# Modulation sums of a decoder layer: which tiles VectorE takes and which TensorE takes

## The edit

VectorE sums all sixteen tiles of the first step, in the order in which the buffers land (0 to 7, 12 to 15, 8 to 11), and tiles 0 to 13 in later steps. TensorE keeps tiles 14 and 15 of later steps: eight direct matmuls instead of sixteen, none in the first step. The waits before a load follow the new counts; buffer 3 is loaded again after the fourteenth sum of the step before. In the step with j = 1 the low parts of h come after the second accumulation instead of the fourth.

```diff
--- before.py
+++ after.py
@@ -74,7 +74,7 @@
 T_SB = {0: 0, 1: 512, 3: 896, 2: 1024}
 P_SB = {3: 0, 2: 512, 1: 896, 0: 1152}
 ACW = 256
-FIRST_DVE = 12
+FIRST_DVE = 14
 ADA_STEPS = 128
 CMP_AT = (2, 6)
 
@@ -332,6 +332,13 @@
 
         UF = NH
 
+        def sums_before(j):
+
+            return KT + FIRST_DVE * (j - 1) if j else 0
+
+        def tiles_of(j):
+            return FIRST_DVE if j else KT
+
         def await_tile(eng, g, t):
 
             if t < 3:
@@ -380,12 +387,12 @@
             ada_p = A["ada_w"][0].rearrange("(k p) n -> p k n", p=P)
             for j in range(GCH):
                 for s in (0, 1, 3, 2):
-                    if j >= 1 and s < 3:
-
-                        sp.wait_ge(first_acc, FIRST_DVE * (j - 1) + 4 * (s + 1))
-                    elif j >= 1:
-
-                        sp.wait_ge(first_pe, j)
+                    if j >= 1:
+
+                        sp.wait_ge(first_acc, sums_before(j - 1) + min(4 * ((0, 1, 3, 2)[s] if j == 1 else s) + 4, tiles_of(j - 1)))
+                        if s == 3 and j >= 2:
+
+                            sp.wait_ge(first_pe, j - 1)
                     for comp in range(2):
                         c0 = D * comp + ACW * j
                         sp.dma_start(ada_first[s][:, :, comp, :], ada_p[:, 4 * s:4 * s + 4, c0:c0 + ACW]
@@ -590,13 +597,16 @@
 
             def first_groups():
 
+                nd = KT - FIRST_DVE
+
                 def direct(j, ns):
 
                     for i in ns:
-                        n, kk = i // 4, i % 4
-                        last = mm(PS[:, 7 if j else 5, n:n + 1], ada_first[3][:, kk, n // 2, P * (n % 2):P * (n % 2 + 1)],
-                                  silu_c[:, FIRST_DVE + kk:FIRST_DVE + kk + 1], start=kk == 0, stop=kk == 3)
-                    if 15 in ns:
+                        n, kk = i // nd, i % nd
+                        k = FIRST_DVE + kk
+                        last = mm(PS[:, 7, n:n + 1], ada_first[3][:, k % 4, n // 2, P * (n % 2):P * (n % 2 + 1)],
+                                  silu_c[:, k:k + 1], start=kk == 0, stop=kk == nd - 1)
+                    if 4 * nd - 1 in ns:
                         last.then_inc(first_pe, 1)
 
                 def sums(j, ns):
@@ -609,11 +619,8 @@
                     if 3 in ns:
                         last.then_inc(mod_pe, 1)
 
-                pe.wait_ge(first_in[3], 32)
-                pe.wait_ge(silu_done, 1)
                 pe.wait_ge(bank_free[5], 1)
-                direct(0, range(16))
-                pe.wait_ge(first_acc, FIRST_DVE)
+                pe.wait_ge(first_acc, sums_before(1))
                 sums(0, range(4))
                 for j in range(GCH):
                     more = j < GCH - 1
@@ -638,7 +645,7 @@
                                     else:
                                         pe.wait_ge(part_out, j)
                                 i = CK * (t - 1) + kk
-                                direct(j + 1, range(16 * i // 6, 16 * (i + 1) // 6))
+                                direct(j + 1, range(4 * nd * i // 6, 4 * nd * (i + 1) // 6))
                     pe.wait_ge(w_lo, 2 * j + 2)
                     for t in range(3):
                         b = 4 + t
@@ -653,7 +660,7 @@
                                 last.then_inc(tile_done, 1)
                             if more and t == 0:
                                 if kk == 0:
-                                    pe.wait_ge(first_acc, FIRST_DVE * (j + 2))
+                                    pe.wait_ge(first_acc, sums_before(j + 2))
                                 sums(j + 1, (2 * kk, 2 * kk + 1))
 
                     pe.wait_ge(mod_ready, min(j + 2, GCH))
@@ -1331,9 +1338,10 @@
                 ks = slice(CK * j, CK * (j + 1))
                 at_j = mod[:, 0:2, ks]
                 b = 7 if j else 5
-                then(v.tensor_tensor(at_j, PS[:, b, 0:2 * CK].rearrange("p (c k) -> p c k", c=2),
-                                     adab[:, 0:2 * KT].rearrange("p (c k) -> p c k", c=2)[:, :, ks], ALU.add))
-                v.tensor_tensor(at_j, PS[:, b, 2 * CK:4 * CK].rearrange("p (c k) -> p c k", c=2), at_j,
+                bias = adab[:, 0:2 * KT].rearrange("p (c k) -> p c k", c=2)[:, :, ks]
+                if j:
+                    then(v.tensor_tensor(at_j, PS[:, b, 0:2 * CK].rearrange("p (c k) -> p c k", c=2), bias, ALU.add))
+                v.tensor_tensor(at_j, PS[:, b, 2 * CK:4 * CK].rearrange("p (c k) -> p c k", c=2), at_j if j else bias,
                                 ALU.add).then_inc(mod_ready, 1)
                 dve.wait_ge(mod_ready, j + 1)
                 then(v.scalar_tensor_tensor(out=mod[:, 1, ks], in0=mod[:, 1, ks], scalar=1.0,
@@ -1348,7 +1356,7 @@
             for j in range(GCH):
                 if j >= 1:
                     lo(2 * j - 2)
-                for k in range(FIRST_DVE):
+                for i, k in enumerate(range(FIRST_DVE) if j else (*range(8), *range(12, 16), *range(8, 12))):
                     if k % 4 == 0:
                         dve.wait_ge(first_in[k // 4], 32 * (j + 1))
                     part = acc_first[:, 2 * (j % 2) + k % 2, :]
@@ -1356,10 +1364,10 @@
                     if k < 2:
                         v.tensor_scalar(part, src, silu_c[:, k:k + 1], None, ALU.mult).then_inc(first_acc, 1)
                     else:
-                        dve.wait_ge(first_acc, FIRST_DVE * j + k - 1)
+                        dve.wait_ge(first_acc, sums_before(j) + i - 1)
                         v.scalar_tensor_tensor(out=part, in0=src, scalar=silu_c[:, k:k + 1], in1=part,
                                                op0=ALU.mult, op1=ALU.add).then_inc(first_acc, 1)
-                    if k == 7 and j == 0:
+                    if i == 11 and j == 0:
 
                         dve.wait_ge(rb_pe, 1)
                         v.tensor_copy(ssf[:, :], PS[:, 7, :]).then_inc(bank_free[7], 1)
@@ -1367,7 +1375,7 @@
                     if j >= 1:
                         if k == 1:
                             modulation(j - 1)
-                        if k == 3:
+                        if k == (3 if j > 1 else 1):
                             h_low(2 * j - 2)
                             h_low(2 * j - 1)
                         if k == 8:
```

## What the kernel has to compute

```python
mod = (jax.nn.silu(c) @ ada_w[layer] + ada_b[layer])[:, None, :]   # 2048 x 12288, f32
sh1, sc1, g1, sh2, sc2, g2 = jnp.split(mod, N_MOD, axis=-1)
h = rms_norm(x, norm1_gain[layer]) * (1 + sc1) + sh1
proj = h @ w_in[layer]
...
x = x + g1 * (y @ w_out[layer])
h2 = rms_norm(x, norm2_gain[layer]) * (1 + sc2) + sh2
ffn = (jax.nn.silu(h2 @ ffn_w_gate[layer]) * (h2 @ ffn_w_up[layer])) @ ffn_w_down[layer]
x = x + g2 * ffn
```

## Baseline

| | |
|---|---|
| time, median of 3 runs | 2447.77 us (2445.94 to 2450.39) |
| profiled execution | 2444.67 us, span 2443.0 us |
| busy, whole span | PE 98%, PEld 80%, DVE 47%, ACT 28% |
| busy, 100 to 120 us | PE 19.42, DVE 16.49 of 20 us |
| DMA, 100 to 120 us | share 0.94, 314 GB/s |
| granted clock, 20 to 40 / 40 to 60 / 100 to 120 us | 0.77 / 0.72 / 1.00 |
| three projection matmuls at full clock (chain, at 50.31 us) | 0.64 us |

### Profiler output for the unedited kernel

One profiled execution on the slowest core, in us unless ns is written; L12 is line 12 of the kernel. 1 busy time (PEld: TensorE's weight loads), 2 busy tenths in 40 slices (PEclk: granted clock), 3 DMA queues, 4 the chain that ended last, 5 costly groups with the idle time before them and its releaser, 6 DMA issues.

```text
span 2443.0 us, 27766 instructions
## 1 busy us (share of the span) xinstructions
PE 2392.8 (98%) x10955; PEld 1960.2 (80%) x10955; DVE 1139.4 (47%) x1531; ACT 684.4 (28%) x987; POOL 82.4 (3%) x80
## 2 busy tenths in 40 slices
PE   6999999999999999999999999999999999999998
PEld 5887787888876788788888888888888888888887
DVE  4876976586767333523333333323342333333334
ACT  3234324234146322422221222121222222222212
POOL 0001100021001000000000000000000000000000
PEclk8999999999999999999999999999999999999999
DMA  9986681777630332233223322233223322333233
GB/s 311 302 284 215 231 304 51 251 247 251 192 104 18 122 111 95 78 98 101 94 94 95 101 95 94 95 99 99 94 94 96 101 94 94 95 101 96 94 95 104
DMA packets 177998, 329.42 MB, mean 135 GB/s; under 512 B 14457, under 2 KB 59999, under 8 KB 176776
## 3 DMA queue, kind: packets, MB, share of 16 engines
q1 hardware_dynamic: 177928, 328.47, 40.8%
HBM read 320.02 MB, written 11.03 MB: 136 GB/s over the span
## 4 chain that ended last, share of the span: by engine, by line
PE 92%; DVE 3%; issue 1%; ACT 1%; DMA 1%; SPq 0%; ACTq 0%; DVEq 0%
PE PS L580 26%; PE PS L581 26%; PE PS L582 26%; PE PS L744 2%; PE PS L720 2%; PE PS L587 2%; PE PS L588 2%; PE PS L589 2%; PE PS L597 1%; PE PS L735 1%; PE PS L606 1%; PE PS L865 1%; DVE acc_first L1360 1%; DMA stage<-in_w_in 0%; DVE acc L1400 0%
## 5 line engine op out<-in xcount | busy, mean ns | idle before, releaser
L580 PE MATMUL PS<-hhi,whi 128*128 128x512 f32 x2176 | 855.9, 393 | 12.9 <-DVE hlo L1315 4.2
L582 PE MATMUL PS<-hhi,wlo 128*128 128x512 f32 x2176 | 848.3, 390 | 0.0
L581 PE MATMUL PS<-hlo,whi 128*128 128x512 f32 x2176 | 848.3, 390 | 0.0
L1387 DVE TENSOR_TENSOR wlo<-stage,whi 128x1024 fp32r<-128x1024 f32 x240 | 294.2, 1226 | 860.5 <-ACT whi L1041 860.5
L1041 ACT ACTIVATE whi<-stage 128x1024 fp32r<-128x1024 f32 x240 | 254.6, 1061 | 1007.3 <-PE PS L582 1007.3
L580 PEld LDWEIGHTS PS<-hhi,whi 128*128 128x128 f32 x2176 | 409.7, 188 | 102.2 <-issue 12.1
L582 PEld LDWEIGHTS PS<-hhi,wlo 128*128 128x128 f32 x2176 | 409.4, 188 | 85.8
L581 PEld LDWEIGHTS PS<-hlo,whi 128*128 128x128 f32 x2176 | 409.6, 188 | 82.9 <-issue 0.7
L1310 DVE TENSOR_TENSOR wlo<-stage,whi 128x1024 fp32r<-128x1024 f32 x144 | 183.1, 1272 | 294.2 <-ACT whi L1035 294.2
L1035 ACT ACTIVATE whi<-stage 128x1024 fp32r<-128x1024 f32 x144 | 152.7, 1062 | 505.5 <-PE PS L582 390.5
L580 PE MATMUL PS<-ghi,whi 128*128 128x512 f32 x704 | 274.0, 389 | 1.5 <-DVE xT L1725 1.5
(11 more groups left out here) (243 smaller groups left out, 1467.9 us busy)
## 6 DMA issues: line engine op xcount, KB each, us to landing
ada_ring<-in_ada_w SPq DMA_DIRECT2D x128, 512.0 KB, 4.9
stage<-in_ffn_w_gate SPq DMA_DIRECT2D x88, 512.0 KB, 3.4
stage<-in_ffn_w_up SPq DMA_DIRECT2D x88, 512.0 KB, 3.5
stage<-in_ffn_w_down SPq DMA_DIRECT2D x88, 512.0 KB, 3.6
stage<-in_w_in SPq DMA_DIRECT2D x80, 512.0 KB, 6.3
ada_first<-in_ada_w SPq DMA_DIRECT2D x64, 512.0 KB, 5.5
stage<-in_w_out SPq DMA_DIRECT2D x32, 512.0 KB, 3.7
xnat<-in_x SPq DMA_DIRECT2D x4, 1024.0 KB, 7.8
```

The lines of the kernel that those rows point to most:

```text
L580: mm(PS[:, b, :], whi[:, slot, kk, cols], rhi, start=start, stop=False)
L581: mm(PS[:, b, :], whi[:, slot, kk, cols], rlo, start=False, stop=False)
L582: return mm(PS[:, b, :], wlo[:, slot, kk, cols], rhi, start=False, stop=stop)
L1387: v.tensor_tensor(wlo[:, j % NW, :, :], stage[:, j % NSTAGE, :, :], whi[:, j % NW, :, :].bitcast(F32), ALU.subtract).then_inc(w_lo, 1)
```

## A guess before measuring

A once-per-step loop between TensorE and VectorE was taken as the bound. Later steps 7 us, first step 4.6 us and low parts 1.3 us made 13 us, of which 12 was kept: 2436 us, range 2429 to 2443.

## On the chip

About level: a run takes 0.48% less time than it did.

The changed kernel takes 2434.46 us (median of 6 runs, 2429.28 to 2436.97) against 2446.32 us in the same runs for the kernel before (6 runs, 2443.03 to 2450.39). The ratio is 0.9952, 95% interval 0.9941 to 0.9963: 11.9 us faster.

A forecast was written before the change was run, and what follows sets the result against it.

The forecast's parts named there:

- The first step, 4.6 us: Start of the stage: VectorE finishes sixteen tiles near 33.3 us, so TensorE's first sums begin 4.6 us sooner.
- The low parts of h taken earlier, 1.3 us: Step with j = 1: taking the low parts of h before two accumulations gives another 1.3 us.
- The later steps, 15.9 us each and 7 us in all: TensorE-VectorE loop: TensorE gives back 1.9 us a step, VectorE becomes the limit; 1.2 us gained in six steps.
- The price of a direct matmul, 0.24 us: TensorE's part of the loop: three projections with three direct matmuls 1.37 us, projections alone 0.64 us, so 0.24 us each.
- Transfers as a limit close by: Loads of each later step: 5.24 MB at 314 GB/s and a share of 0.94, 15.7 us at a full share.
- The other side, a step of 18 us from late landings of the last buffer: Last buffer's load awaits VectorE's fourteenth sum: steps about 18 us, kernel 2452 us; chance of slower by over 0.2%: 0.04.

## Review

### Why the prediction was right, and where its terms were not

The prediction said 2436 us, 12 us faster, with a range of 2429 to 2443. Measured were 2434.46 us, 11.9 us faster.

**Main cause.** The kernel became faster because one-column matmuls of TensorE left the loop between TensorE and VectorE that sets the pace of the first 170 us, and VectorE had idle time to take the tiles over. Putting the TensorE work back by doing each of the eight remaining direct matmuls twice, with loads, waits and VectorE's sums unchanged, brought the step from 15.75 us back to 17.1 us and left the kernel only 5.3 us faster than before (2439.46 us against 2444.73 in the same runs) instead of 11.9. The other part is the start: with only the first step changed the kernel took 2439.31 us against 2446.52, and with only the later steps changed 2438.09.

**The first step, 4.6 us: right.** The prediction saw that TensorE's sums waited behind thirty-two instructions of direct matmuls, 6.96 us and nearly all of it at half clock, while VectorE had been idle before. Most of that idle time was a wait of 4.20 us for TensorE, ahead of a copy that the change moved behind the tiles; 1.17 us was a wait for a landing. The first h1t moved from 41.94 to 37.35 us, 4.59 us: TensorE's sums began 4.39 us sooner, and VectorE has one small addition less ahead of h1t.

**The low parts of h taken earlier, 1.3 us: not borne out in the changed kernel.** The projections did start 1.1 us sooner (39.79 us, and 40.86 us with the move undone), but in the step that follows TensorE idled 1.78 us for VectorE's fourteenth sum, and that had waited for a landing at 46.05 us. With the move undone the kernel took 2433.92 us, no more than 2434.46, though runs that spread over 8 us cannot show 1.3 us. The step that failed was to take an earlier start as a gain without asking what TensorE waits for next.

What shortened the step after the first h1t, from 19.20 to 17.74 us, the prediction did not count. Before, TensorE ran the first of that step's projections at half clock for 5.6 us, from 45.49 us to about 51; after, for about 3.2 us, from 39.79 us to about 43. With only the first step changed TensorE did not wait for the sums in this step, and it fell to 17.21 us: 1.1 us is the shorter way from h1t to the projections (2.44 us against 3.55), and the rest, 0.9 us, is about what the shorter stretch at half clock gives, 0.8 us (an estimate: 3.8 us of it from 40.11 us on, 1.8 us less than before, at 0.43 us a matmul instead of 0.23). So there the early low parts did pay.

**The later steps, 15.9 us each and 7 us in all: the mechanism right, the terms off both ways.** The prediction let TensorE give back 1.9 us a step, spent VectorE's 2.8 us of idle time on two accumulations, and called VectorE the new limit. Clean steps were 15.75 us, with VectorE busy throughout but for 0.76 us. Its neighbours in the trace:

```profile
133.32 1.23 DVE L1317 TENSOR_TENSOR wlo<-stage,whi 128x1024 fp32r<-128x1024 f32 x1
134.46 0.88 DVE L1365 TENSOR_SCALAR acc_first<-ada_first,silu_c 128x512 f32<-128x512 f32 x2
136.09 0.17 DVE L1343 TENSOR_TENSOR mod<-PS,adab 128x4 f32<-128x4 f32 x1 [0.76 <-PE PS L616]
...
145.72 3.39 DVE L1368 SCALAR_TENSOR_TENSOR acc_first<-ada_first,silu_c,acc_first 128x512 f32<-128x512 f32 x5
149.07 1.22 DVE L1317 TENSOR_TENSOR wlo<-stage,whi 128x1024 fp32r<-128x1024 f32 x1
```

From 133.32 to 149.07 is one step, and there is one idle time in it, the wait for TensorE's sums. Three of the six steps were longer, 17.33, 16.47 and 16.24 us, each with a spell at half clock, and the one of 16.47 with a wait of 0.64 us for a landing besides. So the six took 97.35 us against 102.66 before, a gain of 5.3 us where 7 were counted and six clean steps would have given 8.2.

**The price of a direct matmul, 0.24 us: close, but from a misread line.** The 0.64 us that the prediction subtracts as the time of three projection matmuls at full clock is the piece of a single matmul in the chain, at 50.31 us, where the clock was still rising (granted clock 0.50 from 48 to 50 us, 0.73 from 50 to 52). That place in TensorE's timeline, and three matmuls in a row at full clock:

```profile
50.17 0.77 PE L580 MATMUL PS<-hhi,whi 128*128 128x512 f32 x1
50.75 0.56 PE L581 MATMUL PS<-hlo,whi 128*128 128x512 f32 x1
51.14 0.40 PE L582 MATMUL PS<-hhi,wlo 128*128 128x512 f32 x1
...
61.15 0.40 PE L580 MATMUL PS<-hhi,whi 128*128 128x512 f32 x1
61.39 0.39 PE L581 MATMUL PS<-hlo,whi 128*128 128x512 f32 x1
61.61 0.39 PE L582 MATMUL PS<-hhi,wlo 128*128 128x512 f32 x1
61.84 0.40 PE L580 MATMUL PS<-hhi,whi 128*128 128x512 f32 x1
```

Three at full clock take 0.69 us (61.15 to 61.84). Three projections with three direct ones took 1.37 us, so a direct one costs 0.23 us, and eight of them 1.8 us. The runs agree: with sixteen direct matmuls the step was 17.12 us, and with eight of them, and VectorE relieved of two tiles so that it was not the limit, 15.33 us. That the misreading did little harm is luck.

**Transfers as a limit close by: wrong.** The prediction worked out 15.7 us a step at a full share. With half of the ada_w bytes left away the clean step stayed at 15.75 us; with two tiles left out of VectorE's sums and all bytes moved it was 15.33 us at 330 GB/s. In the changed kernel's profile VectorE waited for a landing twice in the later steps, 1.78 us in the second step of the stage and 0.64 us later.

**The other side, a step of 18 us from late landings of the last buffer: did not come.** Its load now waits for the fourteenth sum, but VectorE's waits for landings in the later steps stayed at those two. How the 2452 us follow from steps of 18 us, the prediction does not work out.

**How much arrives.** In the profiled runs the end of the stage (the partial sum of bank 7 taken back) moved from 176.76 to 167.01 us, 9.75 us: 4.59 at the first h1t, 1.46 in the step after it, 5.31 in the six steps, and 1.61 lost again behind the last h1t, where the fourth spell lies. The span fell by 12.0 us. Outside the stage, too, both profiles have stretches below full clock, and not the same ones: 780 to 800 us had 0.91 before and 1.00 after, 240 to 260 us had 1.00 before and 0.91 after. So the last 2.2 us is not put down to a cause, and single runs of the changed kernel differ by up to 7.7 us. That 12 us were forecast and 11.9 came is in part luck: of the forecast terms the first step came as counted, the later steps gave less, and gains that nobody had counted filled the gap.

**Why the parts do not add up.** Alone they gain 7.2 and 8.4 us, together 11.9. The profiles show a larger gap at the end of the stage: 6.3 and 10.2 us alone, 9.75 together. Some 2.8 us of it is there at the second h1t: both changes shorten the step before it, which took 19.20 us before, 17.21 with the first step changed, 16.44 with the later ones and 17.74 with both, as VectorE's sums and the landing at 46.05 us then hold it. Another 2.4 us is in the six steps (94.96 us with only the later steps changed, 97.35 with both), and 1.6 us behind them. There the changed kernel's profile has four spells at half clock against one with only the later steps changed. How much of that is the chance of one execution is open: with the low parts of h late, and the later steps as in the changed kernel, the profile had one.

### What to carry to other kernels

Where two engines pass a result back and forth once a step, take the step from the same instruction in successive steps, and price a move of work by what it takes out of the loop and by the idle time of the receiver in that loop: here 1.8 us out, and 2.8 us of slack for both that and 1.3 us of new work, so the receiver became the limit at 15.75 us where the giver alone would have allowed 15.33. Once the receiver is full, the giver begins to wait, and in the eight profiles of this case such waits of TensorE went together with drops of the clock. That a balance which leaves the receiver a little slack is worth more than the last tile moved is suggested by this and not tested: no run moved one tile instead of two. And check a price against the rows around it: one line of a chain can be one slow instruction and not the three it is taken for. An instruction that starts sooner is a gain only if the next thing that its engine waits for comes sooner too.

### What the runs showed of the hardware

TensorE's clock fell to half in the middle of a stage in which it was busy nearly all the time (23.74 of 24 us from 60 to 84 us at a granted clock of 1.00, then 7.83 of 8 us at a mean of 0.79). Spells appeared between 52 and 170 us in the profiles of the four kernels in which TensorE waited for VectorE's sums (the changed kernel; only the later steps changed; half the bytes; the low parts of h late), and in none of the four in which it did not (before; only the first step changed; two tiles left out; direct matmuls doubled). The waits are short: TensorE's weight loads in the changed kernel waited for the sums for 0.6 us at most in the steps from 70 to 135 us, and TensorE was idle for 1.78 us until 51.31 us, shortly before the first spell. That the waits cause the spells was not tested by itself, and outside the stage stretches below full clock stand in the profiles of the kernels without these waits as well (before, 680 to 700 us: 0.83).

The Trainium skill, "TensorE: Matmul & The Clock Gate", section "A second HAM failure mode: psum-queue depth-cycling", tells of a kernel whose short idle stretches between groups of matmuls made the clock swing between its two levels. The profiles here agree in kind, with their four kernels against four.

Steps of 15.75 us with a spell in them took 16.2 us (16.24 in the changed kernel, 16.21 with only the later steps changed, 16.23 and 16.25 with half the bytes), and the one with the long spell from about 53 to 60 us took 17.33. The kernel without two of VectorE's tiles was 9.1 us faster than the changed one, of which the step length explains 0.42 us in six steps, 2.5 us; it had no spells between 52 and 170 us, and its four runs lay within 0.8 us, where six of the changed kernel spread over 7.7 us. The changed kernel's fastest run had a mean clock of 0.993 and its slowest 0.989.

Projection matmuls in the spells followed each other after 0.43 us, in the chain of waits after (the first line is again a matmul right behind one-column ones):

```profile
54.47 0.64 PE PS L587
55.10 0.43 PE PS L588
55.53 0.43 PE PS L589
```

At full clock they followed each other after 0.23 us (three in 0.69 us, 61.15 to 61.84 us in the kernel before). The Trainium skill, "TensorE: Matmul & The Clock Gate", section "Wait — 56ns, not 53.3ns?", has the spacing of matmuls of 512 columns at 426.7 ns at the low level and 215.7 ns at the high one. At the low level the trace agrees; at the high one it shows about 5% more, and the trace decides here.
